# A transposed factor kept in the other half of the partitions, in the block inversion of an RWKV-7 / MoE layer

## The chip, the cores and the metric

The kernel runs on one core of a Trainium2 chip. The metric is the device time of one execution in microseconds (us), as a median over runs. One more execution was profiled; all rows come from it.

## What is computed

The reference is one transformer layer over 256 tokens of width 1024: an adaptive norm whose shifts and scales come from c @ w_ada, the projection x @ w_in, a mixer of eight RWKV-7 heads and eight attention heads with a forget gate, the output projection, a norm, a router over 32 experts (four for each token), the experts' gated feed-forward, and a last norm. Only the recurrence matters here:

```python
def step(state, inp):
    r_t, k_t, v_t, d_t, kk_t, a_t = inp
    sa = jnp.einsum('bhvk,bhk->bhv', state, -kk_t)
    state = (state * d_t[:, :, None, :]
             + sa[..., None] * (kk_t * a_t)[:, :, None, :]
             + v_t[..., None] * k_t[:, :, None, :])
    y_t = jnp.einsum('bhvk,bhk->bhv', state, r_t)
    return state, y_t
```

The kernel doesn't step through the tokens. It cuts the 256 tokens into two chunks of 128 and solves, for each of the 16 pairs of head and chunk (a unit, u), a unit lower triangular system of 128 x 128, for which it needs the inverse of that matrix. All arithmetic is in 32-bit floats.

## The kernel before

The inverse of a unit is built by doubling. Its two diagonal blocks of 64 x 64 are inverted at the same time, one in partitions 0 to 63 and one in partitions 64 to 127. Td holds the inverses so far, TdT the same blocks transposed, both as [128, 16 units, 64], both with block 0 in the lower partitions and block 1 in the upper ones. Five levels double the size of the finished blocks from 2 to 64; each level runs once for units 0 to 7 and once for 8 to 15, which makes steps s = 0 to 9. A step is

- `level_x(s)` (L1470, instructions on L1481): X = L·Td, two small products for each unit, into bank 4
- `take_x(s)` on ScalarE (L657 to L663): bank 4 is copied to XT_
- `level_t(s)` (L1488, instructions on L1499 and L1502): for each unit two products TdT·X into bank 6 and two products X·TdT into bank 7
- `update(s)` on VectorE (L1004, instructions on L1010 and L1012): bank 6 goes into Td and bank 7 into TdT, under a mask.

Steps 10 and 11 make the off-diagonal block Toff (L1484, L1504, L1015), with one product for each unit. Then `apply_t` and `apply_rest` (L1577, L1578, L1587) multiply with TdT and Toff.

The profile's names: LR is the matrix L and its relatives, `rows` is a half of the partitions. A matmul of 64 x 64 takes a quarter of TensorE's array: the partitions of its operands are the quarter's rows, and the partitions of its output are the quarter's columns. A product in 32-bit floats shows in the trace as two weight loads and two matmul instructions.

TensorE's order is written by hand. Steps 0 to 6 of `level_t` stand between the projection's last tiles (`project`, L1349: 16 instructions each): level_t(s), level_x(s+1), project. Steps 7 to 10 stand in the loop over the first attention heads (h = 1 to 4):

```python
for h in range(1, 5):
    level_t(6 + h)
    level_x(7 + h)
    late_rows((2 * h - 1, 2 * h) if h < 4 else (7,))
    scores(h)
    turn_probs(h - 1)
    if h >= 2:
        attend(h - 2)
```

Here `late_rows` (L1314) multiplies with blocks of w_ada as they are loaded, `scores` is on L1548 and L1549, `turn_probs` (L1558) transposes the softmax of head h-1 that VectorE made in `weigh` and `normalize` (L1052 to L1067), and `attend` is on L1567 to L1569. VectorE's order in this loop is weigh(h), normalize(h-1), update(7+h).

The rest of the mixer, the output projection (L1678, semaphore wo_mm), norm and router follow, and then a loop over items of 32 tokens each with its expert. SyncE's queue loads the experts' weights into slots (`ring_free`, `free`, L386 on), each as soon as its slot is free: one after tx_mm (the end of `apply_rest`), two after y_mm, the others after wo_mm or later.

Of the kernel before, what the change touches and what calls it, by code (L numbers as in the profile page):

```python
# [26 lines left out]
P = 128  # L27
# [4 lines left out]
HD = 64  # L32
NH = 8
# [4 lines left out]
NU = NH * TT  # L38
# [15 lines left out]
BLK = 64  # L54
GU8 = NU // 2
STEPS = 2 * (len(LEVELS) - 1)
# [20 lines left out]
def build(nc, x, c, w_ada, b_ada, norm1_g, w_in, mu_shift, w0, w2, a0, a2, g2, k_k, k_a, r_k, gn_w,  # L77
# [3 lines left out]
    with ctx:  # L81
        sems = {}

        def S(name):

            if name not in sems:
                sems[name] = ctx.enter_context(nc.semaphore(name))
            return sems[name]
# [48 lines left out]
        def at_slot(n, name, shape, dt=F32, off=0):  # L137
            return place(name, shape, dt, base + n * SLOT + off)[0]
# [44 lines left out]
        A0t = at_slot(5, "A0t", [P, NC])  # L183
        Kbt = at_slot(5, "Kbt", [P, NC], off=2048)
        qsq = at_slot(8, "qsq", [P, NF, T])
        ksq = at_slot(9, "ksq", [P, NF, T])
        osq = at_slot(10, "osq", [P, NF, T])
        qkinv = at_slot(11, "qkinv", [P, 2 * T])
# [4 lines left out]
        LR = place("LR", [P, NU, 4, P], F32, ring_at + 4 * KT * NC * 4)[0]  # L193
        t_at = ring_at + SRING * KT * NC * 4
        Td = place("Td", [P, NU, BLK], F32, t_at)[0]
        TdT = place("TdT", [P, NU, BLK], F32, t_at + 4096)[0]
        Toff = place("Toff", [BLK, NU, BLK], F32, t_at + 8192)[0]
        XT_ = place("XT_", [P, 2, GU8 * BLK], F32, t_at + 12288)[0]
# [5 lines left out]
        levdT = tail("levdT", [P, len(LEVELS) - 1, BLK], I8)  # L204
# [80 lines left out]
        bank = [ctx.enter_context(nc.psum_tensor(f"bank{i}", [P, NC], F32)) for i in range(8)]  # L285
# [73 lines left out]
        def pairs(b, at=0):  # L359

            first = at + b // 2 * 2 * P + b % 2
            return slice(first, first + 2 * P - 1, 2)

        def tile_of(h):

# [165 lines left out]
        def _(act_e):  # L531
            a = nc.scalar
            nrows = 0
            for name, src in (('c', c[0]), ('norm1_g', norm1_g[0]), ('mu_shift', mu_shift[0]), ('w0', w0[0]),
                              ('a0', a0[0]), ('k_k', k_k[0]), ('k_a', k_a[0]), ('gn_w', gn_w[0]),
                              ('gn_b', gn_b[0]), ('b_ada', b_ada[0, 0:2 * D])):
                n = src.shape[0] // P
# [119 lines left out]
            def take_x(s):  # L657

                act_e.wait_ge(S("x_mm"), s + 1)
                if s >= 2:  # L660
                    act_e.wait_ge(S("tt_mm"), s - 1)
                rows = slice(0, P) if s < STEPS - 2 else slice(HD, P)
                a.activation(XT_[rows, s % 2, :], bank[4][rows, :], ACT.Copy).then_inc(S("x_ev"), 1)  # L663

            take_x(0)
# [62 lines left out]
            for m in range(NF):  # L728
                act_e.wait_ge(S("sums_mm"), 13)
                i = a.activation(yT[:, m, :], bank[(7, 4)[m // 2]][:, (m % 2) * T:(m % 2) * T + T], ACT.Copy,  # L730
                                 scale=colof('gn_w', m))
# [100 lines left out]
        def _(dve):  # L832
            v = nc.vector
# [75 lines left out]
            for m in range(NF):  # L909
                for cc in range(TT):  # L910
                    i = v.tensor_tensor_scan(cum[:, m, cc * P:(cc + 1) * P],
                                             ones[:, 0:P], logd[:, m, cc * P:(cc + 1) * P], 0.0,
                                             ALU.mult, ALU.add)
# [76 lines left out]
            for g in range(2):  # L990
                dve.wait_ge(S("nL_T"), g + 1)
                us = slice(8 * g, 8 * g + 8)
                v.copy_predicated(Td[:, us, :], levd[:, 0:1, :].to_broadcast([P, GU8, BLK]),
                                  bank[6 + g][:, :].rearrange("p (u t) -> p u t", u=GU8))
                for half in range(2):
                    rows = slice(half * HD, half * HD + HD)
                    i = v.copy_predicated(TdT[rows, us, :], levdT[rows, 0:1, :].to_broadcast([HD, GU8, BLK]),
                                          LR[rows, us, 0, rows])
                i.then_inc(S("T_up"), 1)
            dve.wait_ge(S("sums_mm"), 7)  # L1000
# [3 lines left out]
            def update(s):  # L1004

                n, g = 1 + s // 2, s % 2
                us = slice(8 * g, 8 * g + 8)
                dve.wait_ge(S("tt_mm"), s + 1)
                if s < STEPS - 2:
                    v.copy_predicated(Td[:, us, :], levd[:, n:n + 1, :].to_broadcast([P, GU8, BLK]),  # L1010
                                      bank[6][:, :].rearrange("p (u t) -> p u t", u=GU8))
                    v.copy_predicated(TdT[:, us, :], levdT[:, n:n + 1, :].to_broadcast([P, GU8, BLK]),  # L1012
                                      bank[7][:, :].rearrange("p (u t) -> p u t", u=GU8)).then_inc(S("T_up"), 1)
                else:
                    v.tensor_copy(Toff[:, us, :], bank[7][0:HD, :].rearrange("p (u t) -> p u t", u=GU8))\  # L1015
                        .then_inc(S("T_up"), 1)
# [28 lines left out]
            def weigh(h):  # L1045

                dve.wait_ge(S("s_mm"), h + 1)
                if h >= 2:
                    dve.wait_ge(S("pr_T"), h - 1)
                p_h = pr[:, h % 2, :]  # L1050
                b = bank[h % 2]
                tt(p_h[:, 0:P], b[:, 0:P], causal[:, :], ALU.add)  # L1052
                tt(p_h[:, 2 * P:3 * P], b[:, 2 * P:3 * P], causal[:, :], ALU.add)
                v.tensor_copy(p_h[:, P:2 * P], b[:, P:2 * P]).then_inc(S("s_ev"), 1)
                dve.wait_ge(S("s_ev"), h + 1)
                v.tensor_reduce(rmax[:, h % 2, 0:1], p_h[:, 0:P], AX.X, ALU.max)
                step(v.tensor_reduce(rmax[:, h % 2, 1:2], p_h[:, P:3 * P], AX.X, ALU.max))
                ts(rmax[:, h % 2, :], rmax[:, h % 2, :], -1.0, None, ALU.mult).then_inc(S("smax"), 1)
# [10 lines left out]
            for h in range(4):  # L1069
                weigh(h)  # L1070
                if h:
                    normalize(h - 1)
                update(7 + h)
            weigh(4)
            normalize(3)
            update(11)
# [225 lines left out]
        def _(pe):  # L1302
# [167 lines left out]
            def level_x(s):  # L1470

                g, whole = s % 2, s < STEPS - 2
                pe.wait_ge(S("T_up"), s + 1 if s >= 2 else g + 1)
                if s:
                    pe.wait_ge(S("x_ev"), s)
                for n in range(GU8):
                    u = GU8 * g + n
                    for half in range(2):
                        rows = slice(half * HD, half * HD + HD)
                        if whole:  # L1480
                            i = mm(bank[4][rows, n * BLK:(n + 1) * BLK], LR[rows, u, 0, rows], Td[rows, u, :],  # L1481
                                   start=True, stop=True)
                        elif half:
                            i = mm(bank[4][HD:P, n * BLK:(n + 1) * BLK], LR[0:HD, u, 0, HD:P], Td[0:HD, u, :],  # L1484
                                   start=True, stop=True)
                i.then_inc(S("x_mm"), 1)

            def level_t(s):  # L1488

                g, whole = s % 2, s < STEPS - 2  # L1490
                pe.wait_ge(S("x_ev"), s + 1)
                pe.wait_ge(S("T_up"), 2 + s)
                for n in range(GU8):
                    u = GU8 * g + n
                    at = slice(n * BLK, (n + 1) * BLK)
                    if whole:
                        for half in range(2):
                            rows = slice(half * HD, half * HD + HD)
                            mm(bank[6][rows, at], TdT[rows, u, :], XT_[rows, s % 2, at], start=True, stop=True)  # L1499
                        for half in range(2):  # L1500
                            rows = slice(half * HD, half * HD + HD)
                            i = mm(bank[7][rows, at], XT_[rows, s % 2, at], TdT[rows, u, :], start=True, stop=True)  # L1502
                    else:
                        i = mm(bank[7][0:HD, at], XT_[HD:P, s % 2, at], TdT[HD:P, u, :], start=True, stop=True)  # L1504
                i.then_inc(S("tt_mm"), 1)

            level_x(0)
# [64 lines left out]
            def apply_t(n):  # L1572

                cc, rhs, b = ((0, MV[:, 0, :], 4), (1, MV[:, 1, :], 6), (1, A0t[:, :], 7))[n]
                for h in range(NH):
                    cols = slice(h * HD, (h + 1) * HD)
                    mm(bank[b][0:HD, cols], TdT[0:HD, cc * NH + h, :], rhs[0:HD, cols], start=True, stop=True)  # L1577
                    i = mm(bank[b][HD:P, cols], Toff[:, cc * NH + h, :], rhs[0:HD, cols], start=h == 0, stop=False)  # L1578
                i.then_inc(S("tx_half"), 1)

            def apply_rest(n):

                cc, rhs, b = ((0, MV[:, 0, :], 4), (1, MV[:, 1, :], 6), (1, A0t[:, :], 7))[n]
                pe.wait_ge(S("tx_half"), n + 1)
                for h in range(NH):
                    cols = slice(h * HD, (h + 1) * HD)
                    i = mm(bank[b][HD:P, cols], TdT[HD:P, cc * NH + h, :], rhs[HD:P, cols], start=False, stop=h == NH - 1)  # L1587
                i.then_inc(S("tx_mm"), 1)

            def outputs(u, last_):  # L1590
# [278 lines left out]
```

## Time and profile before

| | us |
|---|---|
| median of 3 runs | 1389.85 |
| lowest and highest | 1388.44, 1391.1 |
| the profiled execution | 1391.75 |
| its span in the trace | 1390.0 |
| TensorE busy | 1159.7 |
| VectorE, ScalarE, GpSimd busy | 278.1, 217.7, 78.3 |

The span is the stretch that the trace covers; 1.75 us of the profiled execution lie around it. PE is TensorE, PEld its weight loads, DVE VectorE, ACT ScalarE, POOL GpSimd, SPq SyncE's queue. PEclk is the clock granted to TensorE, where 1.00 is 2.4 GHz and 0.50 is 1.2 GHz. The ends of matmuls are modelled, so work that streams is measured from start to start.

### The profile page before, as it was taken

How to read it: one execution, taken by the hardware profiler on the slowest of the kernel's cores; microseconds unless marked ns; L12 is line 12 of the kernel's file. 1: busy time of each engine (PE TensorE's matmuls, PEld its weight loads, DVE VectorE, ACT ScalarE, POOL GpSimd, SP SyncE). 2: the span in 40 equal slices, each digit the busy share in tenths (PEclk: the TensorE clock that was granted, in tenths of full speed). 3: DMA queues.
4: the chain of work that ended last, by engine and by line, in shares of the span. 5: the costliest groups of instructions: out<-in, count | busy, mean ns of one | idle time of the engine just before them, and what ended most of it. 6: DMA issues, size and time to landing. Idle time of an engine off the chain costs nothing.

```text
span 1390.0 us, 29000 instructions
## 1 busy us (share of the span) xinstructions
PE 1159.7 (83%) x11279; PEld 558.6 (40%) x11280; DVE 278.1 (20%) x806; ACT 217.7 (16%) x486; POOL 78.3 (6%) x197
## 2 busy tenths in 40 slices
PE   4989998898899677667799999977768789769994
PEld 1768885563544122122244444422113334324441
DVE  0254523223511001000121212110001111101212
ACT  2221122112211011000111111110001111101111
POOL 8000000002000000000000000000000000000000
PEclk9999998658899878777899999987778989979996
DMA  9432119516789999999979998999999997999175
GB/s 354 177 121 92 62 62 338 208 62 239 301 347 422 422 422 422 422 422 422 414 313 422 422 402 334 422 422 421 422 422 422 422 422 298 423 422 422 63 322 237
DMA packets 81263, 458.17 MB, mean 330 GB/s; under 512 B 6950, under 2 KB 8064, under 8 KB 32048
## 3 DMA queue, kind: packets, MB, share of 16 engines
q1 hardware_dynamic: 79280, 452.00, 79.9%
q0 software_dynamic: 1440, 5.13, 1.1%
q10 hardware_dynamic: 512, 0.60, 0.1%
q8 instruction: 24, 0.39, 0.1%
q14 instruction: 7, 0.06, 0.0%
HBM read 455.58 MB, written 2.11 MB: 329 GB/s over the span
## 4 chain that ended last, share of the span: by engine, by line
PE 54%; DMA 22%; SPq 15%; DVE 3%; issue 2%; ACT 2%; ACTq 1%; DVEq 0%
DMA raw<-in_w_down 20%; PE bank L1769 16%; PE bank L1782 9%; SPq L350 9%; PE bank L1349 7%; SPq L354 5%; PE bank L1811 3%; PE bank L1678 2%; PE bank L1742 2%; PE bank L1314 2%; PE bank L1791 2%; DMA odd<-in_w_gate_up 1%; PE bank L1499 1%; PE bank L1758 1%; PE bank L1502 1%
## 5 line engine op out<-in xcount | busy, mean ns | idle before, releaser
L1782 PE MATMUL bank<-raw,aT 128*32 128x256 f32 x3328 | 240.3, 436 | 73.6 <-DMA raw<-in_w_down 71.0
L1769 PE MATMUL bank<-raw,xT 128*32 128x512 f32 x1600 | 212.3, 658 | 54.8 <-DMA raw<-in_w_gate_up 38.2
L1769 PE MATMUL bank<-odd,xT 128*32 128x512 f32 x1664 | 209.3, 632 | 34.1 <-DMA odd<-in_w_gate_up 34.1
L1782 PEld LDWEIGHTS bank<-raw,aT 128*32 128x32 f32 x3328 | 113.4, 121 | 211.7 <-DMA raw<-in_w_down 124.2
L1253 DVE TENSOR_TENSOR gated<-bank,bias_i 128x256 f32<-128x256 f32 x51 | 21.7, 425 | 748.8 <-PE bank L1791 748.8
L1769 PEld LDWEIGHTS bank<-raw,xT 128*32 128x32 f32 x1600 | 49.4, 115 | 182.4 <-DMA raw<-in_w_gate_up 90.7
L1349 PE MATMUL bank<-hT,raw 128*128 128x256 f32 (+1 forms) x496 | 116.6, 395 | 2.4 <-ACT hT L570 2.4
L1769 PEld LDWEIGHTS bank<-odd,xT 128*32 128x32 f32 x1664 | 48.3, 112 | 156.5 <-DMA odd<-in_w_gate_up 76.4
L1349 PEld LDWEIGHTS bank<-hT,raw 128*128 128x128 f32 (+1 forms) x496 | 95.2, 195 | 21.2 <-issue 5.8
L517 POOL TENSOR_TENSOR gatehot<-onehot,gates 128x128 f32<-128x128 f32 x102 | 38.5, 399 | 944.9 <-PE bank L1758 923.3
L768 ACT ACTIVATE evy<-bank 128x256 f32<-128x256 f32 x52 | 19.9, 383 | 450.3 <-PE bank L1782 450.3
L1811 PE MATMUL bank<-evy,scat 32*128 32x256 f32 x832 | 75.7, 434 | 0.6 <-ACT evy L768 0.5
L775 ACT ACTIVATE evg<-bank 128x512 f32<-128x512 f32 x51 | 30.4, 597 | 263.5 <-PE bank L1769 263.5
L1742 PE MATMUL bank<-h,onehot 128*32 128x256 f32 x832 | 62.8, 425 | 0.0
L1742 PEld LDWEIGHTS bank<-h,onehot 128*32 128x32 f32 x832 | 30.4, 124 | 52.0 <-issue 45.1
L1811 PEld LDWEIGHTS bank<-evy,scat 32*128 32x128 f32 x832 | 33.4, 188 | 34.2 <-issue 32.7
L1791 PE MATMUL bank<-ident,evg 128*128 128x128 f32 x204 | 38.0, 309 | 0.0
L1791 PEld LDWEIGHTS bank<-ident,evg 128*128 128x128 f32 x204 | 28.3, 208 | 16.9 <-issue 16.9
L797 ACT ACTIVATE sig<-gated 128x256 f32<-128x256 f32 x51 | 21.3, 417 | 64.1 <-DVE gated L844 64.1
L844 DVE TENSOR_SCALAR onehot<-slots,pos 128x32 f32<-128x32 f32 x104 | 20.1, 238 | 52.8 <-issue 51.0
L1314 PE MATMUL bank<-raw,csw 128*32 128x512 f32 x192 | 27.4, 708 | 2.8 <-DMA raw<-in_w_ada 2.8
L785 ACT ACTIVATE xT<-bank 128x256 f32<-128x256 f32 x52 | 19.9, 383 | 44.2 <-PE bank L1750 44.2
(380 smaller groups left out, 893.4 us busy)
## 6 DMA issues: line engine op xcount, KB each, us to landing
raw<-in_w_gate_up SPq DMA_DIRECT2D x128, 1024.0 KB, 21.9
raw<-in_w_down SPq DMA_DIRECT2D x128, 1024.0 KB, 18.4
odd<-in_w_gate_up SPq DMA_DIRECT2D x128, 1024.0 KB, 25.8
raw<-in_w_ada SPq DMA_DIRECT2D x12, 2048.0 KB, 9.4
raw<-in_w_in SPq DMA_DIRECT2D x7, 2048.0 KB, 8.0
raw<-in_w_out SPq DMA_DIRECT2D x2, 2048.0 KB, 10.8
raw<-in_w_in SPq DMA_DIRECT2D x1, 1056.0 KB, 5.3
x_sb<-in_x SPq DMA_DIRECT2D x1, 1024.0 KB, 5.0
```

Source lines behind the costliest of these rows:

```text
L350: sp.dma_start(gu_slab(u, p), gu_src(e, u)).then_inc(S(f"gu_loaded{u}_{p}"), 16)
L354: sp.dma_start(dn_slab(u), dn_src(e, u)).then_inc(S(f"dn_loaded{u}"), 16)
L517: ins = g.tensor_tensor(gatehot[:, t, :, :], onehot[:, t, :].unsqueeze(1).to_broadcast([P, CT, CAP]), gates[:, t, bass.ds(e_i, 1)].unsquee ...
L775: a.activation(evg[:, :], bank[0][:, :], ACT.Copy).then_inc(S("gu_ev"), 1)
L1314: i = mm(bank[b][q * CAP:(q + 1) * CAP, :], csw[:, k, CAP - 1 - row:2 * CAP - 1 - row], raw[:, slot_of(n), k, :], start=first and half == ...
L1349: i = mm(bank[n % 2][0:w, 0:T], raw[:, slot_of(where_m), k, (m % 4) * P:(m % 4) * P + w], hT[:, k, :], start=(n_k == 0), stop=(n_k == KT - 1))
L1678: i = mm(bank[WO_BANK[n]][:, :], src, raw[:, slot_of(where[('out', j)]), 4 * part + k, :], start=part == 0 and k == 0, stop=part == 1 and ...
L1742: g = mm(bank[3][j * CAP:(j + 1) * CAP, 0:NQ], onehot[:, t, :], h2[:, t, j * NQ:(j + 1) * NQ], start=t == 0, stop=t == TT - 1)
L1769: g = mm(bank[0][j * CAP:(j + 1) * CAP, :], xT[:, u % 2, u // 2, :], gu_slab(u, p)[:, j * NC:(j + 1) * NC], start=u == 0, stop=u == KT - 1)
L1782: g = mm(bank[1][j * CAP:(j + 1) * CAP, 0:NQ], aT[:, k % 4, k // 4, :], dn_slab(u)[:, at:at + NQ], start=k == 0, stop=k == KT - 1)
L1791: g = tr(bank[2][:, b * P:(b + 1) * P], evg[:, pairs(b)], ident[:, :])
L1811: g = mm(o, scat[rows, t * P:(t + 1) * P], evy[rows, :], start=False, stop=last_)
```

## The change

TdT and XT_ now hold block 0 in the upper partitions and block 1 in the lower ones. level_x therefore writes bank 4 from the lower partitions to the upper ones and the other way round; the two products into bank 6 do the same, and the two into bank 7 stay in their half. VectorE's first fill of TdT writes to the other half of the partitions than it reads from. The last two steps use partitions 0 to 63 of XT_. For `apply_t` and `apply_rest`, TdT is copied into TdU with its halves exchanged, by two VectorE copies of 64 partitions x 1024 elements, behind update(9) and ahead of weigh(3).

```diff
+        TdU = at_slot(8, "TdU", [P, NU, BLK])
...
+        def halves(half):
+
+            return slice(half * HD, half * HD + HD), slice((1 - half) * HD, (1 - half) * HD + HD)
...
-                rows = slice(0, P) if s < STEPS - 2 else slice(HD, P)
+                rows = slice(0, P) if s < STEPS - 2 else slice(0, HD)
                 a.activation(XT_[rows, s % 2, :], bank[4][rows, :], ACT.Copy).then_inc(S("x_ev"), 1)
...
-                    rows = slice(half * HD, half * HD + HD)
-                    i = v.copy_predicated(TdT[rows, us, :], levdT[rows, 0:1, :].to_broadcast([HD, GU8, BLK]),
+                    rows, other = halves(half)
+                    i = v.copy_predicated(TdT[other, us, :], levdT[other, 0:1, :].to_broadcast([HD, GU8, BLK]),
                                           LR[rows, us, 0, rows])
...
                 update(7 + h)
+                if h == 2:
+                    dve.wait_ge(S("T_up"), 2 + STEPS - 2)
+                    for half in range(2):
+                        rows, other = halves(half)
+                        v.tensor_copy(TdU[rows, :, :], TdT[other, :, :])
...
                         if whole:
-                            i = mm(bank[4][rows, n * BLK:(n + 1) * BLK], LR[rows, u, 0, rows], Td[rows, u, :],
+                            i = mm(bank[4][other, n * BLK:(n + 1) * BLK], LR[rows, u, 0, rows], Td[rows, u, :],
                                    start=True, stop=True)
                         elif half:
-                            i = mm(bank[4][HD:P, n * BLK:(n + 1) * BLK], LR[0:HD, u, 0, HD:P], Td[0:HD, u, :],
+                            i = mm(bank[4][0:HD, n * BLK:(n + 1) * BLK], LR[0:HD, u, 0, HD:P], Td[0:HD, u, :],
                                    start=True, stop=True)
...
                         for half in range(2):
-                            rows = slice(half * HD, half * HD + HD)
-                            mm(bank[6][rows, at], TdT[rows, u, :], XT_[rows, s % 2, at], start=True, stop=True)
+                            rows, other = halves(half)
+                            mm(bank[6][rows, at], TdT[other, u, :], XT_[other, s % 2, at], start=True, stop=True)
                         for half in range(2):
-                            rows = slice(half * HD, half * HD + HD)
-                            i = mm(bank[7][rows, at], XT_[rows, s % 2, at], TdT[rows, u, :], start=True, stop=True)
+                            other = halves(half)[1]
+                            i = mm(bank[7][other, at], XT_[other, s % 2, at], TdT[other, u, :], start=True, stop=True)
                     else:
-                        i = mm(bank[7][0:HD, at], XT_[HD:P, s % 2, at], TdT[HD:P, u, :], start=True, stop=True)
+                        i = mm(bank[7][0:HD, at], XT_[0:HD, s % 2, at], TdT[0:HD, u, :], start=True, stop=True)
...
-                    mm(bank[b][0:HD, cols], TdT[0:HD, cc * NH + h, :], rhs[0:HD, cols], start=True, stop=True)
+                    mm(bank[b][0:HD, cols], TdU[0:HD, cc * NH + h, :], rhs[0:HD, cols], start=True, stop=True)
...
-                    i = mm(bank[b][HD:P, cols], TdT[HD:P, cc * NH + h, :], rhs[HD:P, cols], start=False, stop=h == NH - 1)
+                    i = mm(bank[b][HD:P, cols], TdU[HD:P, cc * NH + h, :], rhs[HD:P, cols], start=False, stop=h == NH - 1)
```

## Rows read from the trace of the kernel before

**Rows 1.** Stretches of the span: busy us (instructions) of each engine, PEclk, DMA.

```profile
208.00:265.00 57.00, 49.02 (x583) 30.17 (x579) 16.40 (x51) 12.85 (x29) 0.00 (x0) 0.85 0.87 307
265.00:306.00 41.00, 38.28 (x298) 28.68 (x300) 7.22 (x26) 7.55 (x21) 0.00 (x0) 0.50 0.22 88
359.00:1390.00 1031.00, 847.60 (x8765) 336.84 (x8764) 157.72 (x567) 141.38 (x326) 39.31 (x103) 0.88 0.93 386
```

**Rows 2.** Waits of SyncE's queue from 320 to 400 us: total, times, longest.

```profile
SPq L354 <- PE bank L1678: 42.2, 2, 39.6
```

**Rows 3.** Timeline of TensorE around step 3: start, duration, instructions.

```profile
183.93 3.72 PE L1349 MATMUL bank<-hT,raw 128*128 128x256 f32 x16
187.58 0.33 PE L1499 MATMUL bank<-XT__124,TdT 64*64 64x64 f32 x4
...
189.50 1.10 PE L1481 MATMUL bank<-Td,LR 64*64 64x64 f32 x32
190.53 3.72 PE L1349 MATMUL bank<-hT,raw 128*128 128x256 f32 x16
```

**Rows 4.** Longest waits on one line each, 208 to 290 us.

```profile
DVE pr L1052 <- PE bank L1549: 23.5, 5, 6.2
DVE Td L1010 <- PE bank L1502: 17.0, 4, 5.9
```

**Rows 5.** Timeline of TensorE: steps 8 and 9 of level_t and what follows them.

```profile
226.69 0.33 PE L1499 MATMUL bank<-XT__124,TdT 64*64 64x64 f32 x4
...
229.55 1.70 PE L1481 MATMUL bank<-Td,LR 64*64 64x64 f32 x32
...
241.49 0.48 PE L1499 MATMUL bank<-XT__124,TdT 64*64 64x64 f32 x4
...
244.53 0.22 PE L1499 MATMUL bank<-XT__124,TdT 64*64 64x64 f32 x2
244.55 0.27 PE L1484 MATMUL bank<-Td,LR 64*64 64x64 f32 x1
244.59 0.22 PE L1499 MATMUL bank<-XT__124,TdT 64*64 64x64 f32 x2
244.65 0.22 PE L1502 MATMUL bank<-TdT,XT__124 64*64 64x64 f32 x2
244.65 0.22 PE L1484 MATMUL bank<-Td,LR 64*64 64x64 f32 x1
244.71 0.22 PE L1502 MATMUL bank<-TdT,XT__124 64*64 64x64 f32 x2
...
245.62 3.64 PE L1314 MATMUL bank<-raw,csw 128*32 128x512 f32 x32
```

**Rows 6.** Timeline of TensorE: steps 10 and 11.

```profile
254.96 1.65 PE L1504 MATMUL bank<-TdT,XT__124 64*64 64x64 f32 x13
...
258.20 3.58 PE L1314 MATMUL bank<-raw,csw 128*32 128x512 f32 x16
```

**Rows 7.** Timeline of VectorE: the first fill, update(9), weigh(3), a wide operation.

```profile
157.76 1.46 DVE L997 COPY_PREDICATED TdT<-levdT,LR 64x512 f32<-64x512 int8 x2
...
245.60 0.73 DVE L1012 COPY_PREDICATED TdT<-levdT,bank 128x512 f32<-128x512 int8 x1
251.37 0.29 DVE L1052 TENSOR_TENSOR pr<-bank,causal 128x128 f32<-128x128 f32 x1 [5.04 <-PE bank L1549]
...
271.06 0.74 DVE L844 TENSOR_SCALAR pf<-pf,colv 128x1024 f32<-128x1024 f32 x1
```

**Rows 8.** Granted clock in single microseconds: PE busy (instructions), PEclk, DMA.

```profile
225.00:226.00 1.00, 0.00 (x0) 1.00 1.06 391
226.00:227.00 1.00, 0.78 (x13) 1.00 1.06 391
227.00:228.00 1.00, 1.00 (x34) 0.73 1.03 379
...
231.00:232.00 1.00, 1.00 (x18) 1.00 1.05 387
```

More of the change, by code:

```diff
@@ L1497, in level_t @@
                         for half in range(2):
-                            rows = slice(half * HD, half * HD + HD)
-                            mm(bank[6][rows, at], TdT[rows, u, :], XT_[rows, s % 2, at], start=True, stop=True)
+                            rows, other = halves(half)
+                            mm(bank[6][rows, at], TdT[other, u, :], XT_[other, s % 2, at], start=True, stop=True)
                         for half in range(2):
-                            rows = slice(half * HD, half * HD + HD)
-                            i = mm(bank[7][rows, at], XT_[rows, s % 2, at], TdT[rows, u, :], start=True, stop=True)
+                            other = halves(half)[1]
+                            i = mm(bank[7][other, at], XT_[other, s % 2, at], TdT[other, u, :], start=True, stop=True)
                     else:
-                        i = mm(bank[7][0:HD, at], XT_[HD:P, s % 2, at], TdT[HD:P, u, :], start=True, stop=True)
+                        i = mm(bank[7][0:HD, at], XT_[0:HD, s % 2, at], TdT[0:HD, u, :], start=True, stop=True)
                 i.then_inc(S("tt_mm"), 1)
```

## The prediction

> **What bounds the kernel now.** I read the page's slices first, then the stretches in a table, then SyncE's waits, and last the timeline around the inversion. From 359 us to the end the DMA engines are busy 93% of the time [rows 1]: there the experts' weights set the pace. What can be won ahead of it must reach the start of that stream. SyncE's queue stands 42.2 us in two waits for the output projection's matmuls, L1678, the longest 39.6 us [rows 2], with the slots ahead of these already filled. So the end of L1678 releases the stream, and every microsecond that TensorE gains ahead of it should move the whole rest forward by as much.
>
> Is TensorE the bound there? In the projection loop, steps stand end to end: from 183.93 us on come project, level_t(3) at 187.58, level_x(4) at 189.50 and the next project at 190.53 [rows 3], with no idle time named. The period is 6.60 us, and level_t has 1.92 us of it. In the loop over heads, from 208 to 265 us, TensorE is busy 49 of 57 us [rows 1]. Its idle time there is the softmax of VectorE behind `scores`, while VectorE itself waits for TensorE 23.5 us ahead of `weigh` and 17.0 us ahead of `update` [rows 4]. So level_t lies on the path in all ten steps.
>
> **What level_t costs, and what it may cost.** The 64 instructions of a step take 1.92 us, 30 ns each [rows 3]. The products of a unit use two quarters of the array, lower to lower and upper to upper, two products in each. level_x has 32 instructions in the same two quarters and takes 190.53 - 189.50 = 1.03 us, 32 ns each [rows 3]. So both run at the pace of two busy quarters, some 60 ns for each instruction of a quarter. After the change level_t has one product of a unit in each of four quarters. If all four go at once, the step takes half.
>
> Does the trace show that a further quarter helps? Yes, in one spot. L1484, the step behind level_t(9), uses the quarter from the lower to the upper partitions, which level_t doesn't touch. Its first instruction starts at 244.55 us, while eight instructions of level_t that stand ahead of it in the program start from 244.53 to 244.71 us [rows 5]. The level_t pairs still come 60 ns apart (244.53, 244.59, 244.65, 244.71) as in [rows 3], with L1484 in between. So a third quarter costs the other two nothing, instructions of a free quarter pass those that queue for a busy one, and the weight loads keep up. Four quarters together are in no row: the bounds are nothing gained and half.
>
> A rule speaks against it. The Trainium skill, "TensorE: Matmul & The Clock Gate", section "The mechanism" of its part on packing, has matmuls start in strict program order. By that rule the two instructions of one product, which share a quarter, would hold up the next product, four quarters would give what two give, and the sum would be zero gain. The start of L1484 ahead of six instructions of level_t [rows 5] disagrees with it. I go by the row.
>
> **The sum.** Eight steps (0 to 7) run at full clock: 8 x 1.92 = 15.4 us. Step 8 goes from 226.69 to 229.55 us, 2.86 us, and step 9 from 241.49 to some 244.75 us, 3.26 us [rows 5], most of both at the lower clock. Together 21.5 us, and half of it is **10.7 us saved**.
>
> Against it, the last steps lose overlap. L1484 no longer has a quarter of its own: its three instructions inside level_t's tail [rows 5] cost 3 x 0.05 = 0.15 us. In steps 10 and 11, thirteen of the sixteen instructions of L1504 come ahead of L1484 and three beside it, so 29 places fill the 3.24 us from 254.96 to 258.20 [rows 6]; both now sit in the lower-to-lower quarter, and three places more are 3 x 0.11 = 0.33 us. **0.5 us lost.** apply_t and apply_rest keep their quarters, only the tile's name changes.
>
> VectorE: the two copies into TdU are in no row. The nearest is 0.74 us for 128 x 1024 [rows 7], so from 1.5 us for both to 3.0 us, if a copy across halves took twice as long. update(9) ends at 246.33 us and weigh(3) starts at 251.37 after 5.04 us idle [rows 7], so either is hidden under late_rows and scores on TensorE, whose length stays. Behind the copies on VectorE is weigh(3), for which turn_probs(2) waits; if the cover were gone, the 1.5 to 3.0 us would count in full. apply_t waits for updates 10 and 11 anyway, which come later on the same engine. The first fill now crosses halves: two instructions of 1.46 us end at 159.22 us [rows 7], ahead of level_x(0) at 160.37. At the same price nothing; at twice the price, 2.9 us more for all four, level_x(0) would start 1.8 us late. I take nothing, as the width of a row is the same, and keep 1.8 us for the high end.
>
> What is late next: in the projection loop project's 3.65 us still covers ScalarE's copy into XT_ and VectorE's update. No DMA is issued by the moved instructions; w_ada's blocks are asked for as before, and a head's period falls from 12.9 us to about 11.5, against two blocks whose transfer takes some 10 us at 400 GB/s, by the DMA column of [rows 8]. That stays hidden, with less to spare.
>
> Net: 10.7 - 0.5 = 10.2 us. The profiled execution of 1391.75 us would become 1381.6; the median is 1.9 us lower, so 1389.85 - 10.2 = **1379.6 us**.
>
> **The rivals.**
>
> *All four quarters go, but TensorE's instruction rate binds.* In [rows 5] eleven instructions start from 244.53 to some 244.75 us, 20 ns each, the fastest that the trace shows at this size. At 20 ns a full-clock step takes 1.28 us and saves 0.64, eight of them 5.1; steps 8 and 9, at the lower clock, want 27 ns at best and keep their 3.1. With the loss of 0.5 that is 7.7 us, 1382.2 us. For it: level_t's quarters lose a few ns an instruction already. Against it: three quarters ran without slowing. In the Trainium skill, the same page, "Wait — 56ns, not 53.3ns?", start-to-start is never below about 25 ns; by that the steps would take 1.6 us and the gain would be 5.2 us, an estimate that gives 1384.6. The 20 ns of [rows 5] disagree, over a short stretch.
>
> *No more than two quarters work at a time*, by order of issue or by two row halves writing one column half. Then level_t keeps 1.92 us, only the 0.5 us of lost overlap is left, and the time is 1390.3 us. For it: no row holds four quarters, and the third is seen for 0.2 us. Against it: that very row.
>
> *The clock, on the other side.* TensorE idles at 225 us, and at 227 the clock falls to 1.2 GHz; at 231 it is back [rows 8], after level_t(8) and level_x(9). After the change this work is shorter and its share between two idle spots smaller. If the clock then stayed low through the heads from 227 to 265 us, it would cost this: the mean of 0.85 over 57 us [rows 1] is 17 us at 1.2 GHz, so of these 38 us some 21 are at 2.4 GHz, 16 of them busy after the softmax waits. They would take 16 us more: +16 - 10 = 6 us slower, 1395.6 us. It decides from about 10 us of full-clock work lost. Against it: the dense late_rows (3.6 us, [rows 5]) stands behind each level_t. From 265 to 306 us the clock is 0.50 throughout [rows 1], and has nothing more to lose.
>
> **How the numbers follow.** Four quarters at full pace: 0.66. Bound by instruction rate: 0.14. No gain: 0.12. The clock: 0.06. Something else that costs more than it gives: 0.02. The likeliest case by itself reaches from 1376.5 to 1382.5: one low-clock stretch like that from 227.3 to 230.8 us more or less is about 1.7 us, and the runs lie 1.3 us to either side. The range takes in the rate-bound case and the slow first fill, and reaches from 1376 to 1386; what is outside is the last three cases, 2 in 10. A change under 0.2%, 2.8 us, can't be told from none here; faster by more: 0.80, within: 0.12, slower: 0.08.
>
> **What would show it.** Right: level_t from its first start to that of level_x is near 0.96 us in steps 0 to 7, with starts of L1499 and L1502 interleaved; project to project is 5.6 us; the two copies lie inside VectorE's idle time; L1678 begins 10 us earlier and the stream from 359 us keeps its length. Wrong: level_t at 1.3 us or more; a clock share under 0.85 in the heads; idle time on L1314 for a DMA; or a later part of the path that gives the gain back.

## The result and the profile after

| | before, us | after, us |
|---|---|---|
| median of 10 runs each | 1389.94 | 1385.78 |
| lowest and highest | 1386.93, 1391.14 | 1382.22, 1388.56 |
| ratio, 95% interval | | 0.9971, 0.9958 to 0.9984 |
| the profiled execution | 1391.75 | 1382.39 |
| its span | 1390.0 | 1380.7 |

The change makes the kernel 4.2 us faster (2.2 to 5.8 by the interval), where 10.2 were forecast. The lines moved: level_t is L1509 and L1512, level_x L1491 (steps 10 and 11: L1494), project L1359, late_rows L1324, apply_rest L1597, the output projection L1688.

First the step itself. This is TensorE's timeline around step 4 of the changed kernel, which answers to [rows 3].

```profile
185.33 3.72 PE L1359 MATMUL bank<-hT,raw 128*128 128x256 f32 x16
188.98 0.27 PE L1509 MATMUL bank<-XT__125,TdT 64*64 64x64 f32 x2
188.99 0.27 PE L1512 MATMUL bank<-TdT,XT__125 64*64 64x64 f32 x2
189.09 0.23 PE L1509 MATMUL bank<-XT__125,TdT 64*64 64x64 f32 x2
189.10 0.23 PE L1512 MATMUL bank<-TdT,XT__125 64*64 64x64 f32 x2
...
189.96 1.10 PE L1491 MATMUL bank<-Td,LR 64*64 64x64 f32 x32
190.99 0.48 PE L1359 MATMUL bank<-hT,raw 128*128 128x256 f32 x1
```

The 64 instructions take 189.96 - 188.98 = 0.98 us where they took 1.92. L1509 and L1512, the products into bank 6 and bank 7, start within 0.01 us of each other, in pairs, ahead of L1509's second pair at 189.09 us: four quarters at once. From project to project it is 5.66 us instead of 6.60.

Then the stretches between five marks: the q and k sums, the transposes ahead of the heads, apply_rest, the output projection, the first expert, the end. Columns as in [rows 1]. The kernel before, cut at these marks:

```profile
155.70:210.30 54.60, 54.46 (x868) 44.82 (x864) 20.50 (x31) 11.12 (x20) 0.00 (x0) 1.00 0.26 86
210.30:275.90 65.60, 55.70 (x618) 36.07 (x616) 17.96 (x56) 14.80 (x35) 0.00 (x0) 0.79 0.78 283
275.90:328.70 52.80, 44.70 (x297) 29.25 (x293) 17.02 (x44) 14.27 (x34) 6.52 (x11) 0.63 0.37 146
328.70:384.20 55.50, 47.39 (x182) 25.88 (x183) 22.07 (x61) 7.40 (x15) 2.96 (x10) 0.84 0.67 253
384.20:1390.00 1005.80, 830.51 (x8648) 324.28 (x8648) 145.16 (x519) 135.33 (x314) 37.80 (x100) 0.88 0.93 385
```

And the changed one:

```profile
154.20:202.30 48.10, 47.96 (x869) 38.29 (x864) 20.52 (x31) 11.12 (x20) 0.00 (x0) 1.00 0.27 93
202.30:267.60 65.30, 55.41 (x618) 33.94 (x616) 19.33 (x58) 14.34 (x35) 0.00 (x0) 0.76 0.78 288
267.60:319.40 51.80, 42.69 (x297) 28.50 (x293) 16.99 (x44) 14.27 (x34) 6.50 (x11) 0.66 0.39 149
319.40:376.00 56.60, 48.64 (x185) 27.18 (x186) 22.08 (x61) 7.51 (x15) 2.95 (x10) 0.80 0.67 255
376.00:1380.70 1004.70, 824.60 (x8648) 322.43 (x8648) 145.00 (x519) 135.32 (x314) 37.80 (x100) 0.89 0.93 385
```

Steps 0 to 6 lie in the first stretch: 6.5 us gained, at a clock of 1.00 in both. Steps 7 to 11 lie in the second: 3.5 us of the forecast were theirs, 0.3 are there, and the mean clock is 0.76 instead of 0.79. Each of the three other stretches moves by a microsecond, two down and one up. The start is 1.5 us earlier, in a part that the change doesn't touch.

Where do the heads lose it? TensorE's timeline of the changed kernel from step 8 to the scores of head 3, with the blocks left out that only repeat:

```profile
217.28 0.55 PE L1568 MATMUL bank<-ident,pr 128*128 128x128 f32 x3 [2.28 <-DVE pr L849]
218.83 1.92 PE L1491 MATMUL bank<-Td,LR 64*64 64x64 f32 x32
220.68 4.28 PE L1324 MATMUL bank<-raw,csw 128*32 128x512 f32 x32
224.89 0.49 PE L1558 MATMUL bank<-pf 64*128 64x128 f32 x2
...
231.62 0.37 PE L1509 MATMUL bank<-XT__125,TdT 64*64 64x64 f32 x2
...
233.41 1.91 PE L1494 MATMUL bank<-Td,LR 64*64 64x64 f32 x16
235.25 5.52 PE L1324 MATMUL bank<-raw,csw 128*32 128x512 f32 x32
240.70 0.48 PE L1558 MATMUL bank<-pf 64*128 64x128 f32 x2
```

The same places of the kernel before:

```profile
231.19 3.64 PE L1314 MATMUL bank<-raw,csw 128*32 128x512 f32 x32
234.76 0.48 PE L1548 MATMUL bank<-pf 64*128 64x128 f32 x2
...
249.19 0.49 PE L1548 MATMUL bank<-pf 64*128 64x128 f32 x2
```

Step 9 goes from 231.62 to 233.41 us, 1.79 instead of some 3.2: at half clock too, four quarters halve the step. But `late_rows` behind step 8 takes 224.89 - 220.68 = 4.21 us, and the one behind step 9 takes 240.70 - 235.25 = 5.45 us. Before, the latter took from 245.62 us [rows 5] to the scores at 249.19, 3.57 us, and so did the former, from 231.19 to 234.76 us. L1494 takes 1.84 us, where L1484 took about 1.0. That is 0.6 + 1.9 + 0.8 = 3.3 us given back, and L1491 behind step 8 adds 0.2 (1.85 instead of 1.64). The granted clock says why: it fell during or behind the idle time as before, but it came back further on in the work. Two rows of the kernel before:

```profile
237.00:238.00 1.00, 0.00 (x0) 0.00 (x0) 0.96 (x5) 0.00 (x0) 0.00 (x0) 0.85 1.09 416
244.00:245.00 1.00, 1.00 (x29) 1.00 (x28) 0.02 (x1) 0.00 (x0) 0.00 (x0) 0.74 1.05 385
```

Five of the changed one:

```profile
222.00:223.00 1.00, 1.00 (x12) 0.24 (x8) 0.00 (x0) 0.65 (x3) 0.00 (x0) 0.99 1.03 383
228.00:229.00 1.00, 0.00 (x0) 0.00 (x0) 0.93 (x6) 0.00 (x0) 0.00 (x0) 0.93 0.98 375
229.00:230.00 1.00, 0.68 (x3) 0.50 (x3) 0.26 (x1) 0.00 (x0) 0.00 (x0) 0.50 1.06 391
238.00:239.00 1.00, 1.00 (x12) 0.20 (x5) 0.00 (x0) 0.00 (x0) 0.00 (x0) 0.50 0.00 0
239.00:240.00 1.00, 1.00 (x12) 0.24 (x8) 0.00 (x0) 0.00 (x0) 0.00 (x0) 0.95 0.07 16
```

Before, the clock was back at 231 us, as `late_rows` began [rows 8], and in the next head at 244.5 us, 1.1 us ahead of it. Now it is back at 222.0 us, 1.3 us into `late_rows`, and then, after a fall at 228.9, at 239.0 us, 3.8 us into it. In the first of these heads the low stretch is as long as before, 3.4 us; in the second it is 10.2 us instead of 6.8.

### The profile page after: what moved, and what is told of

Same layout as the page of the kernel before. It is cut to its first block, busy times and chain, and to the rows that moved or that the text cites. A ratio compares the mean times of both kernels' runs of the same rounds, so it can differ in the third digit from the quotient of the medians.

```text
span 1380.7 us, 29002 instructions
## 1 busy us (share of the span) xinstructions
PE 1144.5 (83%) x11279; PEld 548.0 (40%) x11280; DVE 278.6 (20%) x808; ACT 217.4 (16%) x486; POOL 78.2 (6%) x197
## 4 chain that ended last, share of the span: by engine, by line
PE 54%; DMA 23%; SPq 15%; DVE 3%; issue 2%; ACT 2%; ACTq 1%; DVEq 0%
DMA raw<-in_w_down 18%; PE bank L1779 17%; PE bank L1792 9%; SPq L351 9%; PE bank L1359 7%; SPq L355 5%; PE bank L1821 3%; PE bank L1688 2%; PE bank L1752 2%; DMA odd<-in_w_gate_up 2%; PE bank L1324 2%; PE bank L1801 2%; DMA raw<-in_final_g 2%; PE bank L1768 1%; PE bank L1491 1%
## 5 line engine op out<-in xcount | busy, mean ns | idle before, releaser
L1359 PE MATMUL bank<-hT,raw 128*128 128x256 f32 (+1 forms) x496 | 115.0, 391 | 1.7 <-ACT hT L575 1.7
L1359 PEld LDWEIGHTS bank<-hT,raw 128*128 128x128 f32 (+1 forms) x496 | 94.2, 192 | 20.0 <-issue 5.2
L1324 PE MATMUL bank<-raw,csw 128*32 128x512 f32 x192 | 28.8, 741 | 3.8 <-DMA raw<-in_w_ada 3.8
L849 DVE TENSOR_SCALAR onehot<-slots,pos 128x32 f32<-128x32 f32 x104 | 20.1, 238 | 52.8 <-issue 50.0
```

The lines of the kernel that those rows point to most:

```text
L1324: i = mm(bank[b][q * CAP:(q + 1) * CAP, :], csw[:, k, CAP - 1 - row:2 * CAP - 1 - row], raw[:, slot_of(n), k, :], start=first and half == ...
L1359: i = mm(bank[n % 2][0:w, 0:T], raw[:, slot_of(where_m), k, (m % 4) * P:(m % 4) * P + w], hT[:, k, :], start=(n_k == 0), stop=(n_k == KT - 1))
```

## The experiments

The theory was that the clock in the heads takes back what steps 7 to 11 gain. The rival was that a share of everything gained ahead is lost behind the inversion, in the experts' stream. Unless it is said otherwise, each kernel was timed in five rounds beside the kernel before.

**1. Steps 0 to 6 alone.** The new arrangement up to step 6; then TdT is turned back into TdU in two parts, and steps 7 to 11 are as before.

```diff
+            def exchange(dst, src, g, n):
+                us = slice(8 * g, 8 * g + 8)
+                dve.wait_ge(S("T_up"), n)
+                for half in range(2):
+                    rows, other = halves(half)
+                    i = v.tensor_copy(dst[rows, us, :], src[other, us, :])
+                step(i)
...
                 update(s)
+                if s == 5:
+                    exchange(TdU, TdT, 1, 8)
...
+                else:
+                    exchange(TdU, TdT, 0, 9)
                 update(7 + h)
...
+                        if s >= 7:
+                            other = rows
```

> Only steps 0 to 6, which lie between the projection's tiles at full clock, use the four quarters; ahead of step 7 TdT is turned back and steps 7 to 11 are as before. If the clock in the heads takes back what is missing (theory): 7 x 0.94 us saved, and nothing lost in the heads, so about 6.6 us faster than before, at least as fast as the full change (4.2 us). If the missing part is lost behind the inversion, whatever is gained ahead (rival): about 4.2 / 10.2 of it arrives, 2.7 us faster.

Measured: 1381.93 us median against 1389.14, ratio 0.9949 (0.9936 to 0.9963), 7.2 us faster. The theory holds, the rival's 2.7 us is outside the interval of 5.1 to 8.9 us.

**2. Steps 7 to 11 alone.** The reverse: TdT as before up to step 6, then turned into the new arrangement, and back for apply_t.

```diff
+                        if s < 7:
+                            other = rows
...
+                else:
+                    exchange(TdU, TdT, 0, 9)
                 update(7 + h)
                 if h == 2:
                     dve.wait_ge(S("T_up"), 2 + STEPS - 2)
                     for half in range(2):
                         rows, other = halves(half)
-                        v.tensor_copy(TdU[rows, :, :], TdT[other, :, :])
+                        v.tensor_copy(TdT[rows, :, :], TdU[other, :, :])
```

> Only steps 7 to 11, in the loop over the heads, use the new arrangement; steps 0 to 6 are as before. Their sum by the prediction is 0.94 + 1.4 + 1.6 - 0.5 = 3.5 us. Theory (the clock takes it back): between 0.5 us faster and 2 us slower than before, with more time at 1.2 GHz in the heads. Rival (a fixed share is lost later): 1.4 us faster.

Measured: 1389.33 us, ratio 1.0005 (0.9991 to 1.0019). Nothing is gained, as the theory says; the rival's 1.4 us is just outside the interval, which reaches from 1.3 us faster to 2.6 us slower. Its two stretches, in the profile of this kernel:

```profile
152.80:207.20 54.40, 54.26 (x867) 44.62 (x865) 21.05 (x31) 11.13 (x20) 0.00 (x0) 1.00 0.25 85
207.20:273.00 65.80, 55.91 (x619) 34.88 (x619) 20.35 (x61) 14.35 (x35) 0.00 (x0) 0.73 0.78 283
```

The heads take 65.8 us with the halved steps, against 65.6, and the clock is 0.73 against 0.79.

**3 and 4. The clock held in the heads.** TensorE's 2.3 us of waiting for the softmax are filled with matmuls whose result nobody reads, in both kernels. They work on the identity and add nothing to the output.

```diff
+            def keep_busy(h, n):
+                pe.wait_ge(S("T_up"), 9 + h)
+                for _ in range(n):
+                    mm(bank[6][:, 0:P], ident[:, :], ident[:, :], start=True, stop=True)
...
                 scores(h)
+                keep_busy(h, 9)
                 turn_probs(h - 1)
```

> The kernel before, with nine matmuls of 128 x 128 on the identity between scores(h) and turn_probs(h-1), h = 1 to 4, written to a bank that nobody reads then; TensorE waits 2.3 us there for the softmax, and they take 2 us at 2.4 GHz. It is the base for the next kernel. If idle time is what lowers the clock, the heads stay near 1.00 and it is some 5 us faster than before; if fillers don't count, the clock is as before and it is up to 8 us slower (four times 2 us in low clock).

> The changed kernel with the same fillers. Theory: with the clock held in both, the change is worth its sum at full clock, 10 x 0.94 - 0.3 = 9.1 us against the kernel before with fillers. Rival (the missing part is lost behind the inversion): 4 us against it.

Measured: before with fillers 1379.57 us, ratio 0.9924 (0.9903 to 0.9946); after with fillers 1362.78 us, ratio 0.9811 (0.9798 to 0.9825). The first is 9.6 us faster, where some 5 were expected: the fall that lasts, at 265 us before and so 10.9 us ahead of apply_rest, comes 1 us ahead of it now. The two differ by 16.8 us, more than the theory (9.1) or the rival (4) gave. First the kernel before with fillers, the second stretch and the third, from apply_rest to the output projection:

```profile
208.30:263.30 55.00, 53.92 (x691) 36.11 (x691) 17.91 (x56) 14.69 (x35) 0.00 (x0) 0.99 0.92 338
263.30:315.00 51.70, 42.59 (x295) 28.07 (x291) 17.00 (x44) 14.38 (x34) 6.52 (x11) 0.67 0.39 151
```

Then the same two of the changed kernel with fillers:

```profile
202.50:255.00 52.50, 51.19 (x688) 33.06 (x688) 19.33 (x58) 14.23 (x35) 0.00 (x0) 1.00 0.97 359
255.00:298.70 43.70, 34.18 (x298) 22.76 (x292) 16.95 (x44) 14.38 (x34) 6.52 (x11) 0.83 0.47 179
```

With the clock held at 1.00, the halved steps in the heads are worth 55.0 - 52.5 = 2.5 us, which is 3 x 0.94 less the lost overlap. So the steps do gain there, and the clock is what took it. With the first stretch (54.6 against 48.1 us in these two as well) that makes 9.0 us, what the theory gave. The other 8.0 us lie in the third stretch and were not foreseen. The granted clock there, in the kernel before with fillers:

```profile
263.30:282.70 19.40, 19.40 (x132) 12.90 (x128) 2.77 (x10) 4.12 (x10) 0.00 (x0) 0.50 0.28 110
282.70:315.00 32.30, 23.19 (x164) 15.16 (x164) 14.23 (x34) 10.26 (x24) 6.52 (x11) 0.76 0.45 175
```

And in the changed one with fillers:

```profile
263.30:266.60 3.30, 3.30 (x43) 2.97 (x45) 0.00 (x0) 1.21 (x5) 0.00 (x0) 0.50 0.39 164
266.70:280.30 13.60, 10.64 (x107) 7.84 (x104) 4.85 (x19) 2.48 (x9) 0.00 (x0) 1.00 0.01 2
```

The first fall lasts from 262.3 to 282.8 us in the one and from 263.3 to 266.7 us in the other; both fall again later. 19.4 us of work at 1.2 GHz against 3.3 make, by half of the difference, an estimated 8.05 us, which is the size of the gap. Why the clock came back after 3.4 us in the one and after 20.5 in the other, no run shows.

**5 and 6. More fillers.** Fillers also at seven places behind the inversion. For them one wait moves ahead and two are added. For instance:

```diff
+            busy(1, 12)
             pe.wait_ge(S("inv_ready"), 3)
...
+            pe.wait_ge(S("yc_ready"), 1)
+            busy(7, 5)
             pe.wait_ge(S("mixr_ready"), 1)
...
+            busy(4, 11)
             pe.wait_ge(S("sel_ready"), 1)
```

> The changed kernel with the fillers of the heads, and more matmuls of 128 x 128 on the identity at each place behind the inversion where TensorE waits for VectorE or ScalarE: ahead of turn_probs(5) and (6), of the head sums of the attention, of the two products that spread the inverse norms, of the output projection, of the second token block's transposes, and of the router's ranks. Theory (the clock is what is still to be had): the output projection starts at 2.4 GHz, which saves its first 5.5 us of half clock, 2.7 us, and the router's stage of 12.9 us busy at half clock loses up to 6 us; 4 to 9 us less than the 1362.8 us with the fillers of the heads alone. Rival (fillers don't count or get in the way): within 2 us of it or slower.

> The kernel before with all these fillers. Theory: where the clock is held in both kernels, they differ by ten halved steps at full clock, 10 x 0.94 - 0.3 = 9.1 us, and by the clock from 265 to 290 us if this kernel, unlike the changed one, is at 1.2 GHz there. Rival (what is gained ahead is lost later): by 4 us.

Measured: after with all fillers 1358.26 us, ratio 0.9772 (0.9750 to 0.9794), 31.2 us faster than before and 4.5 us under experiment 4 (timed apart from it), at the low end of what was expected. It is the fastest version tried and beats both kernels. Before with all fillers: 1371.88 us, ratio 0.9856 (0.9832 to 0.9879). The two differ by 13.6 us, more than the 9.1 us alone, again with the clock behind step 11: it is at 1.2 GHz from 262.5 to 283.0 us in the one and from 262.6 to 266.0 us in the other. The second, third and fourth stretch of the changed kernel with all fillers:

```profile
202.00:254.40 52.40, 51.17 (x688) 33.05 (x688) 19.33 (x58) 14.23 (x35) 0.00 (x0) 1.00 0.97 359
254.40:296.50 42.10, 40.12 (x370) 29.08 (x366) 16.94 (x44) 14.28 (x34) 6.52 (x11) 0.96 0.47 182
296.50:349.20 52.70, 47.52 (x218) 29.23 (x219) 22.02 (x61) 7.40 (x15) 2.96 (x10) 0.94 0.69 262
```

**7 to 12. More profiles.** Both kernels unchanged, one execution each, for the question whether the stretches repeat.

> The changed kernel once more, for a second profile. Theory: from the q and k sums to the transposes of the values 48.1 us again (six and a half less than before), and from there to the last products with TdT between 63 and 68 us, by the clock in the heads. Rival (a fixed loss): the same length in each profile.

> The kernel before once more, for a second profile. Both: 54.6 us in the first stretch. Theory: the second stretch differs from 65.6 us by a microsecond or more. Rival: 65.6 us again.

> The changed kernel for a third profile, since its two profiles are among its faster executions (1382.4 and 1383.9 us against a median of 1385.8). The stretches of the two, from the q and k sums on: 48.1, 65.0 to 65.3, 51.8, 56.7 us and 1004.7 to 1005.7 us to the end. What is open is where the slower executions lose 3 to 6 us. If in the heads (the clock): the second stretch is 67 us or more. If ahead of the inversion: the q and k sums come later than at 154.5 us. If in the experts' stream: the last stretch is over 1007 us.

> The changed kernel for a fourth profile, with the same three readings: the second stretch at 67 us or more (the clock in the heads), the q and k sums later than at 154.5 us (ahead of the inversion), or over 1007 us from the first expert on.

> The changed kernel for a fifth profile, with the same three readings.

> The kernel before for a third profile. Its two gave 54.6, 65.6, 52.8, 55.4 us and 1005.8 to 1006.4 us, with the q and k sums at 155.7 and 158.8 us. If the spread is made ahead of the inversion, the stretches are the same again and only the first moment differs.

Measured, in us, between the marks of above:

| profile | q and k sums at | to heads | heads | to output projection | to first expert | to the end | from the sums on |
|---|---|---|---|---|---|---|---|
| before, 1st | 155.7 | 54.6 | 65.6 | 52.8 | 55.5 | 1005.8 | 1234.3 |
| before, 2nd | 158.8 | 54.6 | 65.6 | 52.7 | 55.4 | 1006.4 | 1234.7 |
| before, 3rd | 153.4 | 54.6 | 64.7 | 52.9 | 55.4 | 1006.1 | 1233.7 |
| after, 1st | 154.2 | 48.1 | 65.3 | 51.8 | 56.6 | 1004.7 | 1226.5 |
| after, 2nd | 154.6 | 48.1 | 65.0 | 51.9 | 56.8 | 1005.7 | 1227.5 |
| after, 3rd | 154.6 | 48.1 | 65.0 | 51.9 | 56.6 | 1005.4 | 1227.0 |
| after, 4th | 155.7 | 48.1 | 66.0 | 51.6 | 56.6 | 1004.9 | 1227.2 |
| after, 5th | 152.0 | 48.1 | 65.3 | 51.7 | 56.6 | 1005.1 | 1226.8 |

The executions took 1395.28 and 1388.85 us (before, 2nd and 3rd) and 1383.85, 1383.35, 1384.62 and 1380.60 us (after, 2nd to 5th). The second stretch of the kernel before was 65.6 us again in the second profile, where the theory had expected a difference of a microsecond or more; only the third differs, by 0.9 us. From the sums on, the means differ by 7.2 us (1234.2 and 1227.0), and the heads give nothing. What spreads the totals lies ahead of the sums, in code that the change leaves alone: 153.4 to 158.8 us before, 152.0 to 155.7 after. None of the signs that were set for the slower executions of the changed kernel came up beyond that (67 us or more in the heads, over 1007 us at the end), and no execution of 1386 us or more was caught. The profile of experiment 1 was a slow one for its kernel, 1387.99 us against a median of 1381.93: its sums come at 158.9 us, and from there on it takes 1227.4 us like the others. Where the slower executions of the changed kernel lose time has no full answer.

The time that TensorE is busy at 1.2 GHz in the heads, up to the fall that lasts, is 13.5 to 15.8 us in the three profiles of before and 19.8 to 21.4 us in all six of after, read from quarters of a microsecond. The means differ by 5.3 us; at full clock that work takes half, so an estimated 2.7 us are lost. Read in the same way, the two kernels of the first experiments fall on the two sides: 21.5 us with the halved steps in the heads alone (experiment 2), 15.4 us and, in a second profile, 13.5 us without them (experiment 1). So the longer time at 1.2 GHz goes with the halved steps in the heads.

**13 and 14. Timed again.** 7.2 us in the profiles and 4.2 in the timed runs don't agree. The changed kernel and steps 0 to 6 alone ran once more on one chip, beside the kernel before.

> The changed kernel, timed once more beside the kernel before and the projection steps alone. If the heads steps gain nothing and cost nothing (theory, from the stretches of the profiles): 6 to 8 us faster than before, and within 1 us of the projection steps alone. If they cost 3 us in unprofiled executions: 4 us faster than before and 3 us behind the projection steps alone.

> Steps 0 to 6 alone in the new arrangement, once more: 6 to 7.5 us faster than before by both; it is the mark for the run beside it.

Measured: the change 1383.10 us against 1390.30, ratio 0.9950 (0.9933 to 0.9968), 7.2 us faster; steps 0 to 6 alone 1381.11 us, ratio 0.9929 (0.9911 to 0.9948), 9.2 us faster, more than expected. A sixth profile of the change has 1227.1 us from the sums on. The intervals of the two timings, 2.2 to 5.8 and 4.5 to 9.3 us, overlap from 4.5 to 5.8 us only, and the profiles say 7.2 us: how much of 4.2 to 7.2 us is the change's own stays open.

Steps 0 to 6 alone were ahead of the whole change both times, by 3.9 us in timings made apart and by 2.0 us side by side. That is neither of the two expected outcomes, less than 1 us or 3 us. Side by side the executions hardly overlap, 1379.7 to 1382.7 us against 1381.5 to 1385.9, so a cost of some 2 us from the heads' steps is likelier than none. The profiles show none of it: from the sums on, steps 0 to 6 alone take 1227.4 and 1226.7 us, and the whole change 1226.5 to 1227.5. Whether the heads' steps cost something stays open.

## Why the prediction was right and wrong

- *TensorE sets the start of the experts' stream*: right. The stream takes 1004.7 to 1006.4 us from the first expert in all profiles of both kernels, and what is gained ahead of it arrives.
- *Four quarters halve the step*: right, 0.98 us, forecast as 0.96. The rule of the Trainium skill that matmuls start in program order ("TensorE: Matmul & The Clock Gate", "The mechanism") doesn't describe these: L1512 stands behind L1509 in the program and starts 0.01 us after its first pair, ahead of its second. The floor of about 25 ns from start to start on the same page ("Wait — 56ns, not 53.3ns?") isn't there either, at 0.98 us / 64 = 15 ns.
- *Steps 0 to 6*: right, 6.5 us of 7 x 0.94.
- *Steps 10 and 11 lose overlap*: right. They take 250.41 - 246.81 = 3.60 us in the changed kernel where they took 3.24; 0.33 was forecast.
- *VectorE's copies are hidden*: right. The two took 1.39 us together, VectorE still waited 6.46 us ahead of weigh(3), and the first fill costs no more across halves (1.48 us for two instructions, where 1.46 us is in [rows 7]).
- *Steps 7 to 9, part of "10.7 us saved"*: **this term failed.** The steps themselves became shorter (step 9 by some 1.4 us), but the sum left everything around them at its old clock. The forecast took the clock as a rival of all or nothing that decides at 10 us, with a chance of 0.06. What the runs show is a part given back in each of two heads: 3.3 us in one profile, an estimated 2.7 us on the mean of all. Experiments 2 and 4 show it from both sides: halved steps with the clock free gain nothing, with the clock held 2.5 us. The sign that the prediction had set, a clock share under 0.85 in the heads, was there: from 200 to 257 us of the changed kernel, the same part of the work as 208 to 265 us in [rows 1], it is 0.81.
- *Steps 8 and 9 priced at the lower clock*: the same error seen from nearer. Their half was put down as 3.1 us, as the clock was low just there; at the full-clock price it is 1.9 us. With part of that work gone, the low stretch reached into `late_rows` instead.
- *From 265 to 306 us nothing to lose*: right for these two kernels. That low stretch was even shorter in the changed kernel, from 256.2 to 286.9 us, and the clock fell again at 290.3 us; the third stretch became 1.0 us shorter and the fourth 1.1 us longer. Experiments 3 to 6 show how much there was to win.
- *The range*: the median of 1385.8 us lies inside the stated 1376 to 1386 us, at its very top. That part had been taken in for the rate-bound case and the slow first fill, and neither came. That is luck, not a right reason.
- The rest of the gap, from 7 us to the 4.2 of the first ten runs, has no shown cause. The scatter ahead of the sums, 153.4 to 158.8 us and 152.0 to 155.7 us, is large enough for it, but no slow execution of the changed kernel was profiled.

## What to carry to other kernels

When TensorE falls to half clock about each wait and recovers in the work behind it, don't count a saving inside the slow stretch at the slow price. Here the slow stretch kept its length (3.4 us) or grew (6.8 to 10.2 us) and covered what came next. By this case, cost such an edit at the full-clock price at most (2.5 us with the clock held), and at nothing as the low end (0.0 us with the clock free). Where TensorE waits for another engine anyway, matmuls that nobody reads, on a bank that is free, can be worth more than the edit: here 9.6 and 17.6 us in the kernel before, and 20 to 28 us in the changed one, against its two timings.

## What the runs showed of the hardware

- Four 64 x 64 quarters of the array, each with its own operands, run together in 32-bit floats: 64 instructions in 0.98 us at 2.4 GHz and in 1.79 us at 1.2 GHz, their weight loads included, with products of two row halves that go to the same partitions in different banks.
- Products of a free quarter pass those of a busy one in the order of starts: L1512 at 188.99 us, L1509's second pair, which the program has ahead of it, at 189.09 us.
- VectorE's masked copies cost the same when they write to the other half of the partitions: 1.48 us for two of 64 x 512, where 1.46 us is in [rows 7]. Two plain copies of 64 x 1024 across halves took 1.39 us, with no counterpart within a half.
- Nine idle-filling matmuls in each of four heads raised the granted clock there from 0.79 to 0.99 and made the kernel before 9.6 us faster.
